# First x tiles rounded on VectorE, and a new order of small work in the last unit of an encoder block

## The edit

- At the start, VectorE and no longer ScalarE makes the hi parts of x tiles 0 and 1 (`tensor_scalar`, the norm's weight as factor); a semaphore of its own, `xv_first`, tells TensorE. ScalarE goes on with the second half of weight piece 0 and with tiles 2 and 3, and squares tiles 0 and 1 after them. VectorE adds the second square after the split of tile 3.
- In the last unit the 16 taps left to it follow a table: 7 in K (three of them between the two halves), 3 in Q, 2 in ZB, 4 in SCORES 0. Before, they were 3, 3, 3, 3 and 4 in K, Q, ZB, SCORES 0 and ZA.
- ScalarE moves the lo products of the last VALUES step before it squares channel blocks 0 to 3; the other squares follow OUT_B's rounding. VectorE subtracts the mean in two halves, one after each VALUES step.
- On VectorE, branch A's LayerNorm and gating work in YB's steps precedes the split of a weight piece. On TensorE the products for the variance stand two k later in YB 3, those for its spread one k earlier in YB 4.

```diff
@@ -326,7 +326,7 @@
         free = {n: sem(f"{n}_free") for n in bank}
         const_ok, hb_ok, vlo_ok, sq_ok, sum_ok, ssq_done, rstd_ok, rv_ok, diag_ok, rb_done = (sem(n) for n in (
             "const_ok", "hb_ok", "vlo_ok", "sq_ok", "sum_ok", "ssq_done", "rstd_ok", "rv_ok", "diag_ok", "rb_done"))
-        xv_hi, xv_lo, xn_ok, h_hi, h_lo = (sem(n) for n in ("xv_hi", "xv_lo", "xn_ok", "h_hi", "h_lo"))
+        xv_first, xv_hi, xv_lo, xn_ok, h_hi, h_lo = (sem(n) for n in ("xv_first", "xv_hi", "xv_lo", "xn_ok", "h_hi", "h_lo"))
         th_ok, dw_ok, tap_ok, csum_ok = (sem(n) for n in ("th_ok", "dw_ok", "tap_ok", "csum_ok"))
         qz_ok, k_hi, k_lo, q_hi, q_lo = (sem(n) for n in ("qz_ok", "k_hi", "k_lo", "q_hi", "q_lo"))
         pad_ok, pt_hi, vs_hi, vs_lo, vlo_moved, part_ok = (sem(n) for n in (
@@ -402,8 +402,11 @@
             if i == 0:
                 steps = iter([(0, k) for k in range(FIRST_TAPS, CONV_STEPS)] + [(1, k) for k in range(FIRST_AHEAD)])
                 return [list(islice(steps, FIRST_COUNTS.get(name, 0))) for name in unit_order(0)]
+            if i == PAIRS - 1:
+                steps = iter([(i, k) for k in range(taps_ahead(i - 1), CONV_STEPS)])
+                return [list(islice(steps, LAST_COUNTS.get(name, 0))) for name in unit_order(i)]
             own = list(range(taps_ahead(i - 1), CONV_STEPS))
-            m = LAST_CONV_END if i == PAIRS - 1 else CONV_END
+            m = CONV_END
             parts = [[(i, k) for k in own[len(own) * s // m:len(own) * (s + 1) // m]] for s in range(m)]
             ahead = range(taps_ahead(i))
             first = max(m, CONV_END + 1)
@@ -415,7 +418,8 @@
             return parts
 
 
-        CONV_END, LAST_CONV_END = 6, 5
+        CONV_END = 6
+        LAST_COUNTS = {("K", PAIRS - 1): 7, ("Q", PAIRS - 1): 3, ("ZB", PAIRS - 1): 2, ("SCORES", 0): 4}
         FIRST_AHEAD, FIRST_TAPS = 12, 10
         FIRST_COUNTS = {("K", 0): 6, ("Q", 0): 4, ("ZB", 0): 2, ("SCORES", 0): 4, ("A", 1): 2, ("SCORES", 2): 4,
                         ("TURN", 0): 2, ("ZA", 0): 2, ("VALUES", 0): 2, ("GA", 0): 2, ("GB", 0): 2, ("VALUES", 2): 2}
@@ -578,6 +582,8 @@
 
                 if k >= 3:
                     act.wait_ge(sum_ok, k - 2)
+                if k < 2:
+                    act.wait_ge(x_in[k], 16)
                 nc.scalar.activation(xsq[:, k % 2, :] if k else sumsq[:, 0:KV], xt[:, k, :], ACT.Square).then_inc(sq_ok, 1)
 
             def split_xv(k):
@@ -683,16 +689,13 @@
             nc.scalar.activation(warm[:, 1:2], half, ACT.Tanh)
             act.wait_ge(w0_in, 16)
             nc.scalar.activation(ws[:, 0, 0, 0:CH], raw[:, 0, 0:CH], ACT.Copy).then_inc(w0_hi, 1)
-            act.wait_ge(ng_in, 16)
-            split_xv(0)
             act.wait_ge(w_in[0], 16)
             nc.scalar.activation(ws[:, 0, 0, CH:D], raw[:, 0, CH:D], ACT.Copy).then_inc(w_hi, 1)
-            split_xv(1)
+            split_xv(2)
             split_hi(1)
+            split_xv(3)
             square_x(0)
-            split_xv(2)
             square_x(1)
-            split_xv(3)
             split_hi(2)
             square_x(2)
             split_xv(4)
@@ -773,10 +776,11 @@
                     step(name, i, pair)
                     if (name, pair, i) == ("VALUES", PAIRS - 1, 0):
                         split_hi(PIECE[("YB", 3)])
+                    if (name, pair, i) == ("VALUES", PAIRS - 1, 2):
 
                         act.wait_ge(dev_ok, 1)
                         nc.scalar.activation(sq[:, 0:4, :], c[:, 0:4, :], ACT.Square).then_inc(dsq_ok, 1)
-                    if (name, pair, i) == ("VALUES", PAIRS - 1, 2):
+                    if (name, i) == ("OUT_B", PAIRS - 1):
                         act.wait_ge(*bank_free("MEAN"))
                         nc.scalar.activation(bank_of("DSQ")[:].rearrange("p (k t) -> p k t", k=2), c[:, 4:6, :],
                                              ACT.Square).then_inc(dsq_ok, 1)
@@ -843,7 +847,12 @@
                                                ALU.add).then_inc(bank_free(what)[0], 1)
 
             def split_xv(k):
-                dve.wait_ge(xv_hi, k + 1)
+                if k < 2:
+                    dve.wait_ge(x_in[k], 16)
+                    nc.vector.tensor_scalar(xv[:, k, 0, :], xt[:, k, :], ng[:, k:k + 1], None, ALU.mult).then_inc(xv_first, 1)
+                    dve.wait_ge(xv_first, k + 1)
+                else:
+                    dve.wait_ge(xv_hi, k - 1)
                 nc.vector.scalar_tensor_tensor(xv[:, k, 1, 0:HALF_ROWS], xt[:, k, WHOLE:KV], ng[:, k:k + 1],
                                                xv[:, k, 0, WHOLE:KV].bitcast(F32), ALU.mult, ALU.subtract)
                 nc.vector.scalar_tensor_tensor(xv[:, k, 1, HALF_ROWS:KV], xt[:, k, 0:WHOLE], ng[:, k:k + 1],
@@ -1034,7 +1043,7 @@
                     swish((name, i), sza[:, i, :], swishes[0])
                 elif name == "K":
                     take_k_lo(i, 0)
-                    if pair == 0:
+                    if pair in (0, PAIRS - 1):
                         taps(ks[:3])
                         ks = ks[3:]
                     take_k_lo(i, 1)
@@ -1074,13 +1083,14 @@
                                                ALU.mult).then_inc(bank_free(("YB", m))[0], 1)
 
             def layernorm(m):
-                if m == -1:
-                    dve.wait_ge(st_done, 1)
-                    for n in range(2):
-                        nc.vector.scalar_tensor_tensor(c[:, fours(n), :],
-                                                       bank_of("MEAN")[:, 0:OWN].unsqueeze(1).to_broadcast([P, 4, OWN]), -1.0 / D,
-                                                       c[:, fours(n), :], ALU.mult, ALU.add).then_inc(
-                                                           bank_free("MEAN")[0] if n else dev_ok, 1)
+                if m < 0:
+                    n = m + 2
+                    if n == 0:
+                        dve.wait_ge(st_done, 1)
+                    nc.vector.scalar_tensor_tensor(c[:, fours(n), :],
+                                                   bank_of("MEAN")[:, 0:OWN].unsqueeze(1).to_broadcast([P, 4, OWN]), -1.0 / D,
+                                                   c[:, fours(n), :], ALU.mult, ALU.add).then_inc(
+                                                       bank_free("MEAN")[0] if n else dev_ok, 1)
                 if m == 0:
 
                     part = bank_of("DSQ")[:].rearrange("p (k t) -> p k t", k=2)
@@ -1114,16 +1124,16 @@
             def two_tiles(q):
                 return bank_of(("TA", q))[:].rearrange("p (k t) -> p k t", k=2)
 
-            LN_AT = [LAST.index(x) for x in (("VALUES", 0), ("OUT_B", PAIRS - 1))]
+            LN_AT = [LAST.index(x) for x in (("VALUES", 0), ("VALUES", 2), ("OUT_B", PAIRS - 1))]
             for n, ((name, i), ks) in enumerate(zip(LAST, taps_at(PAIRS - 1))):
                 step(name, i, PAIRS - 1, ks)
                 if n in LN_AT:
-                    layernorm(LN_AT.index(n) - 1)
+                    layernorm(LN_AT.index(n) - 2)
             for m in range(KT):
                 gate_b(m)
-                split_lo(PIECE[("YB", m)] + LEAD)
                 if m:
                     layernorm(m)
+                split_lo(PIECE[("YB", m)] + LEAD)
             for m in range(KT):
                 dve.wait_ge(g_done, PLAN.index[("YA", m)])
                 b = bank_of(("YA", m))[:, 0:OWN]
@@ -1227,7 +1237,7 @@
             for k in range(KT):
                 p = k // 2
 
-                pe.wait_ge(xv_hi, k + 1)
+                pe.wait_ge(*((xv_first, k + 1) if k < 2 else (xv_hi, k - 1)))
                 if k == KT - 1:
                     token_squares()
                 pe.wait_ge(*((w0_hi, 1) if k == 0 else (w_hi, p + 1)))
@@ -1380,7 +1390,7 @@
             for m in range(3, KT):
                 weights(PIECE[("YB", m)])
                 tile_group(PIECE[("YB", m)], ("YB", m), tb, slice(0, OWN), None, range(KT),
-                           {(3, 2): variances, (4, 4): spread_deviation})
+                           {(3, 4): variances, (4, 3): spread_deviation})
             for m in range(KT):
                 p = PIECE[("YA", m)]
                 weights(p)
```

## The computation

```python
def _layer(x, norm_g, w_in, b_gate, dw_w, dw_b, ln_g, ln_b, w_pw_a, rpb, w_o_b, w_out):
    h = _rmsnorm(x, norm_g)
    proj = h @ w_in
    a_val, a_glu, z_a, q, k, v, z_b, g_logits = jnp.split(proj, ...)
    # branch A: GLU, depthwise convolution of 31 taps, LayerNorm over channels, swish
    y_a = (_conv_module(a_val, a_glu, dw_w, dw_b, ln_g, ln_b) * jax.nn.silu(z_a)) @ w_pw_a
    # branch B: attention on a grid 64 wide, window 8 rows x 16 columns, relative bias
    attn = _neighbourhood_attention(q, k, v, rpb)
    y_b = (attn * jax.nn.silu(z_b)) @ w_o_b
    gates = jax.nn.sigmoid(g_logits + b_gate)
    merged = g_a * y_a + g_b * y_b
    return x + merged @ w_out          # and a final RMSNorm after it
```

## The kernel as it stood

| | before |
|---|---|
| time, median of 3 runs (lowest to highest) | 397.2 us (396.77 to 397.23) |
| profiled execution: its own time | 397.73 us |
| its span (slowest of 8 cores; all 391.8 to 395.9) | 395.9 us |
| TensorE busy | 382.4 us (97%) |
| VectorE / ScalarE / GpSimd busy | 267.8 / 227.1 / 239.6 us |
| chain that ended last: TensorE / VectorE / ScalarE / issue / DMA | 85% / 5% / 4% / 3% / 2% |

### Profiler output for the unedited kernel

One profiled execution on the slowest core, in us unless ns is written; L12 is line 12 of the kernel. 1 busy time (PEld: TensorE's weight loads), 2 busy tenths in 40 slices (PEclk: granted clock), 3 DMA queues, 4 the chain that ended last, 5 costly groups with the idle time before them and its releaser, 6 DMA issues.

```text
span 395.9 us, 7440 instructions; the slowest of 8 cores (391.8 to 395.9 us)
## 1 busy us (share of the span) xinstructions
PE 382.4 (97%) x2768; PEld 365.8 (92%) x2768; DVE 267.8 (68%) x649; ACT 227.1 (57%) x419; POOL 239.6 (61%) x138
## 2 busy tenths in 40 slices
PE   4999999999999999999999999999999999999993
PEld 4788888999999999999999999999999899999882
DVE  0694674887678957858767868677676476755662
ACT  3862565367458548557547647745745756854432
POOL 2248304567966876776776786786776447486301
PEclk9999999999999999999999999999999999999998
DMA  7966425647636535445535544635543343566502
GB/s 186 311 218 191 166 80 166 189 156 209 228 107 188 183 114 168 157 140 161 164 125 159 165 148 144 186 113 155 174 137 108 106 161 108 161 190 207 207 34 106
DMA packets 25283, 63.09 MB, mean 159 GB/s; under 512 B 2720, under 2 KB 9632, under 8 KB 25248
## 3 DMA queue, kind: packets, MB, share of 16 engines
q1 hardware_dynamic: 23504, 59.45, 47.7%
q10 hardware_dynamic: 1744, 3.18, 2.3%
HBM read 59.21 MB, written 3.41 MB: 158 GB/s over the span
## 4 chain that ended last, share of the span: by engine, by line
PE 85%; DVE 5%; ACT 4%; issue 3%; DMA 2%; POOLq 0%; POOL 0%; SPq 0%; DVEq 0%; ACTq 0%
PE pg L1188 60%; PE pg L1196 6%; PE pg L1241 5%; PE pO L1307 3%; PE pa L1292 3%; PE pa L1282 3%; DMA work<-ng 2%; PE pa L1241 1%; PE pC L1196 1%; PE pa L1196 1%; ACT ws L575 1%; DVE pC L873 1%; ACT pa L799 1%; DVE work L1147 0%; PE pa L1206 0%
## 5 line engine op out<-in xcount | busy, mean ns | idle before, releaser
L501 POOL TENSOR_TENSOR ws<-raw,ws 128x1024 fp32r<-128x1024 f32 x82 | 200.5, 2451 | 121.1 <-ACT ws L575 121.0
L1188 PE MATMUL pg<-h,ws 128*128 128x256 f32 (+2 forms) x1920 | 247.6, 288 | 0.6 <-DVE h L1111 0.6
L1188 PEld LDWEIGHTS pg<-h,ws 128*128 128x128 f32 x1920 | 242.7, 190 | 0.9 <-DVE h L1111 0.8
L575 ACT ACTIVATE ws<-raw 128x1024 fp32r<-128x1024 f32 x95 | 99.4, 1051 | 19.7 <-PE pa L1206 7.9
L873 DVE SCALAR_TENSOR_TENSOR pC<-work,pC 128x256 f32<-128x256 f32 x224 | 95.0, 483 | 0.7
L642 ACT ACTIVATE work<-work 128x216 f32<-128x216 f32 (+1 forms) x32 | 16.1, 504 | 18.6 <-DVE work L923 18.6
L1241 PE MATMUL pg<-ws,xg 128*128 128x512 f32 x72 | 22.2, 420 | 3.3 <-ACT xg L585 3.3
L834 DVE TENSOR_TENSOR ws<-raw,ws 128x1024 fp32r<-128x1024 f32 x13 | 17.2, 1323 | 8.6 <-ACT ws L575 8.5
L1196 PE MATMUL pg<-ws,h 128*128 128x512 f32 x96 | 21.9, 389 | 0.0
L1188 PE MATMUL pg<-xg,ws 128*128 128x256 f32 x168 | 21.5, 285 | 0.3 <-DVE xg L959 0.3
L1196 PEld LDWEIGHTS pg<-ws,h 128*128 128x128 f32 x96 | 18.0, 188 | 3.7
(11 more groups left out here) (149 smaller groups left out, 418.6 us busy)
## 6 DMA issues: line engine op xcount, KB each, us to landing
raw<-w SPq DMA_DIRECT2D x95, 512.0 KB, 4.0
work<-v_d SPq DMA_DIRECT2D x48, 60.0 KB
v_d<-work ACTq DMA_DIRECT2D x8, 256.0 KB, 2.2
work<-xt SPq DMA_DIRECT2D x7, 288.0 KB, 10.3
work<-et SPq DMA_DIRECT2D x8, 180.0 KB, 3.7
work<-xo SPq DMA_DIRECT2D x1, 1024.0 KB, 8.8
raw<-w SPq DMA_DIRECT2D x2, 256.0 KB, 7.0
work<-fg SPq DMA_DIRECT2D x1, 512.0 KB, 4.9
```

The costliest lines, as they stand in the source:

```text
L501: nc.gpsimd.tensor_tensor(ws[:, p % NS, 1, :], raw[:, p % NS, :], ws[:, p % NS, 0, :].bitcast(F32), ALU.subtract).then_inc(w_lo[p % NS], 1)
L575: nc.scalar.activation(ws[:, p % NS, 0, :], raw[:, p % NS, :], ACT.Copy).then_inc(w_hi, 1)
L1188: mm = nc.tensor.matmul(out, ws[:, p % NS, wpart, k * P:(k + 1) * P], src[:, k, xpart, cols], start=(k == 0 and xpart == 1), stop=(k == KT ...
```

## Expected

TensorE, busy 97% of the span, was taken to bound the kernel, so only its standstill could be won. Stops 2.0 us plus start 0.3 us, less 0.2 us, gave 397.2 - 2.1 = 395.1 us, range 394.4 to 396.3 us.

## Measured

Run time went down by 0.73%.

| | before | after |
|---|---|---|
| time, median | 397.22 us (396.77 to 398.05, 4 runs) | 394.38 us (393.82 to 394.61, 4 runs) |
| ratio | | 0.9927, 95% interval 0.9906 to 0.9948 |
| span of the slowest core in the profiled run | 395.9 us | 392.6 us |
| A's first product of unit 0 to OUT's first product, all 8 cores | 302.40 to 302.43 us | 299.08 to 299.09 us |
| A's first product of unit 0, first to last core | 60.98 to 65.06 us | 60.51 to 65.13 us |

What follows compares the result with a forecast made beforehand.

Steps and rivals of the forecast that it cites:

- the four stops in and behind the last unit: TensorE's waits for a PSUM bank, branch A's lo part, branch B's last tile and the squares; the change addresses each.
- The four taps in ZA: Last unit, VectorE: they delay the score step some 1.6 us; with them gone TensorE's 0.8 us wait should go wholly.
- the weight split ahead of branch A's work on VectorE: Behind the last unit: branch A's last lo part no longer waits behind it, which should end TensorE's 0.6 us wait.
- the place of the variance's products: Behind the last unit, TensorE: standing two k later, they need not wait for the squares, a wait of 0.3 us.
- The size of the stops, "together 2.0 us": In and behind the last unit: TensorE's four waits, 0.8, 0.6, 0.3 and 0.3 us, together 2.0 us to win.
- The start, 0.3 us: Kernel start: VectorE's rounding of x starts TensorE about 0.4 us earlier; counted as 0.3 us for the low clock.
- the later squares of the x tiles lie off TensorE's path: Kernel start: squaring x tiles later was held to lie off TensorE's path; no size of its own given.
- 0.2 us taken off for work that meets weight splits with little slack: Deduction from the 2.3 us gain, because work moved forward meets weight splits with little slack: 0.2 us.
- The sum: Whole kernel: 2.0 + 0.3 = 2.3 us at most, less 0.2 us, so 397.2 - 2.1 = 395.1 us.

## Looking back

### Why the prediction fell short: a stop of TensorE costs more than its matmuls' idle time

The main cause of the result: every stop of TensorE (a wait in which it stands still) from the last unit to the output is gone, which shortens that stretch from 302.4 to 299.1 us, 3.33 us on each of the 8 cores. With the last unit's part of the change alone the kernel took 393.56 us (ratio 0.9910, interval 0.9875 to 0.9944) and the stretch 299.1 us, with the start's part alone 397.62 us (ratio 1.0009, interval 0.9991 to 1.0027) and 302.4 us.

- **That the four stops in and behind the last unit would end: right, and two of the reasons were tested.** The four taps in ZA no longer stand ahead of the score step, which starts at 309.10 instead of 311.05; the last tile of branch B is ready at 323.6 us (323.15 + 0.41 by VectorE's timeline), where TensorE takes it at 324.41; the third and fourth lo parts of branch A (the wait before had been for the third, and not for the last as the prediction has it) end at 340.4 and 341.8 us, before the four and the six k of YA 0 that precede them (12 and 18 products of 0.12 us from 341.18) are through at 342.6 and 343.3 us. Putting the taps back alone cost 1.29 us, putting the squares ahead of the lo moves again alone 1.26 us. No run put back alone the weight split ahead of branch A's work on VectorE, or the place of the variance's products; that these two orders are needed is argued from the timelines. For the place, moving it two k back was the reason given, and it was not the whole of it: after the change VectorE's sum of the squares is ready at 326.2 us and the products begin at 326.93, and two k (0.72 us) earlier they would have come just as it was ready. With the squares ahead of the moves the sum ended at 327.90 us, and the products, in their later place, still met it (327.95 us).
- **The size of the stops, "together 2.0 us": the step that failed.** The prediction took the idle time of the matmuls' rows: 0.8, 0.6, 0.3 and 0.3 us. The stops cost 3.33 us. The rows of the weight loads had it: 1.0, 0.8, 0.5 and 0.5 us for the same four, and 0.5 us in two more stops before the later transposes, which the matmuls' rows don't list at all. Each of the four is larger by 0.20 to 0.24 us: a stopped run of matmuls is drawn longer at its end, as three transposes with 0.49 us and three with 0.54 us where six in a row take 0.82 us, and that part of the stop counts as busy. The Trainium skill, "Perfetto Trace Analysis", section "Tensor Engine Instruction (MATMUL, LD_WEIGHTS)", states that the end of a matmul in the profile is estimated and not observed. Its section "Identifying the Most-Contended Engine" advises to judge how close TensorE is to its limit by the busy share of the weight loads and not of the matmuls. This trace agrees, with 3.33 us of idle loads beside 3.33 us gained. The idle loads aren't exact for a single stop: the kernels with the taps and with the squares put back listed 1.52 and 1.08 us of them and lost 1.29 and 1.26 us, and that the sums for the whole change agree to a hundredth is in part luck.
- **The start, 0.3 us: wrong, it gave nothing.** The prediction let VectorE's rounding start TensorE 0.4 us earlier and took a part off for slow first products. VectorE took 0.52 us to round a tile (the estimate was 0.39 us), and TensorE's first product began at 9.44 instead of 9.69 us on the slowest core; the norm's weights landed at 8.84 us both times. But the second pass of products then waited for the lo part: VectorE's first subtraction for it took 1.18 us, where the next of the same shape took 0.29 us, and it ended at 10.60 us, just after a weight split of GpSimd (10.52 us). On core 1 of the same execution, where no such split ran beside it, it took 0.28 us.

```profile
9.23 1.29 POOL L542 TENSOR_TENSOR ws<-raw,ws 128x512 fp32r<-128x512 f32 x1 [7.58 <-ACT ws L691]
9.42 1.18 DVE L856 SCALAR_TENSOR_TENSOR xg<-work,xg 128x64 fp32r<-128x64 f32 x1
```

  Nor did the clock rise earlier: the products took 0.43 us each until 14.1 us before the change and until 14.3 us after it, where the record of that core's granted clock begins, at 1.00, and 0.23 us each from there on. So the thirteenth began at 14.65 instead of 14.59 us, and A of the first unit at 65.13 instead of 65.06. Starts of the matmuls on the slowest core, before:

```profile
9.69 1.65 PE L1241 MATMUL pg<-ws,xg 128*128 128x512 f32 x3 [3.34 <-ACT xg L585]
11.14 0.63 PE L1241 MATMUL pa<-ws,xg 128*128 128x512 f32 x1
11.56 1.48 PE L1241 MATMUL pg<-ws,xg 128*128 128x512 f32 x3
12.85 0.63 PE L1241 MATMUL pa<-ws,xg 128*128 128x512 f32 x1
13.27 1.24 PE L1241 MATMUL pg<-ws,xg 128*128 128x512 f32 x3
14.35 0.40 PE L1241 MATMUL pa<-ws,xg 128*128 128x512 f32 x1
```

  and after:

```profile
9.44 1.65 PE L1251 MATMUL pg<-ws,xg 128*128 128x512 f32 x3 [3.10 <-DVE xg L852]
10.89 0.63 PE L1251 MATMUL pa<-ws,xg 128*128 128x512 f32 x1
11.32 1.65 PE L1251 MATMUL pg<-ws,xg 128*128 128x512 f32 x3
12.77 0.63 PE L1251 MATMUL pa<-ws,xg 128*128 128x512 f32 x1
13.19 1.39 PE L1251 MATMUL pg<-ws,xg 128*128 128x512 f32 x3
14.42 0.39 PE L1251 MATMUL pa<-ws,xg 128*128 128x512 f32 x1
```

  The second group of three took 1.65 us after and 1.48 us before: that is the refill behind the wait for the lo part. The lead of 0.25 us at 9.44 has become 0.08 us at 12.77, behind that refill, and a lag of 0.07 us at 14.42, behind the later rise of the clock.
- **That the later squares of the x tiles lie off TensorE's path: wrong on cores that start early.** There TensorE stood for the last sum of squares, 0.2 to 0.6 us on six of the eight cores after the change, and on no core before. It is the start's part that brings this: with it alone four cores stood there for 0.2 to 0.7 us, with the last unit's part alone none. The sum does not come later: on two early cores it ended at 29.77 us before (26.89 + 2.88) and 29.41 us after (26.54 + 2.87), but before, TensorE came to it only at 30.17. TensorE comes earlier now, and meets it. These cores weren't the last to finish, so the time of the whole change doesn't show it.
- **0.2 us taken off for work that meets weight splits with little slack: not needed.** After the change TensorE waits in the last unit and behind it neither for a weight piece nor for the spread of the variance.
- **The sum.** 397.2 - 2.1 = 395.1 us was forecast, 394.38 us measured, just outside the range of 394.4 to 396.3 us. It came that close because the errors offset each other: the stops gave 1.3 us more than counted, the start 0.3 us less. Taking the stops at 3.33 us and the start at 0 would give 393.9 us from the same 397.2; the measured interval of the ratio, 0.9906 to 0.9948, holds it.

### What to carry to other kernels

Read what a stop of TensorE costs in the idle time of its weight loads, not of its matmuls: here 3.3 us against 2.0 us, and the gain was 3.3 us; for one stop, or for one group of stops, the idle loads were off by up to 0.2 us either way. Where stops follow one another, treat them as one chain: taking the first away lets TensorE reach the next wait earlier, so an order that was nearly harmless (0.57 us) becomes worth 1.26 us. Where the start of a core hangs on when its data lands, compare a stretch that begins after it, which here repeats to 0.03 us on eight cores, while four times of the kernel before lie 1.3 us apart (396.77 to 398.05 us).

### What the runs showed of the hardware that was not expected

**A short stop can bring down TensorE's clock, but its length alone does not decide.** In the kernel with the squares of the convolution put back ahead of the lo moves, two cores waited 1.3 us at the start for the sum of the x tiles' squares. Ten products of one column followed, drawn with 1.25 and 1.57 us, and on both cores the granted clock fell in them or at their end, at 32.0 and 31.7 us. On the cores of any run that waited 0.2 to 0.8 us there it stayed at 1.00. But with the last unit's part of the change alone one core stood for 1.80 us up to 15.09 us, for a rounded x tile, and its granted clock stayed at 1.00. What decides is open. Windows of one of the two cores (stretch, its length, TensorE busy, granted clock, DMA share, GB/s):

```profile
33.00:34.00 1.00, 1.00 (x4) 0.50 0.02 8
34.00:35.00 1.00, 1.00 (x3) 0.50 0.00 0
...
38.00:39.00 1.00, 1.00 (x5) 0.76 0.01 4
39.00:40.00 1.00, 1.00 (x6) 1.00 0.00 0
```

A granted clock of 0.50 is the lower level, 1.2 GHz. This core began its first product at 6.00 us, among the first, and reached A of the first unit at 65.0 us, where another core that also began at 6.00 us got there at 60.9. It became the slowest core of its run: a wait that is off the path on most runs took the place of a late start.

**VectorE's last sum of squares takes almost four times as long as the others.** Timeline of the same core, GpSimd, VectorE and TensorE:

```profile
26.77 0.75 DVE L985 TENSOR_TENSOR work<-work 128x576 f32<-128x576 f32 x1
...
27.74 5.21 POOL L505 TENSOR_TENSOR ws<-raw,ws 128x1024 fp32r<-128x1024 f32 x2 [4.50 <-ACT ws L579]
27.89 2.87 DVE L985 TENSOR_TENSOR work<-work 128x576 f32<-128x576 f32 x1
...
30.90 1.57 PE L1232 MATMUL pO<-work 128*128 128x1 f32 x10 [1.25 <-DVE work L985]
```

The same sum takes 0.75 us alone and 2.87 us when it starts just after a weight split of GpSimd, and TensorE's wait ends with it; it did so before the change too (2.88 us), where TensorE came too late to notice. The Trainium skill, "SBUF — State Buffer", section "SBUF: two separate sides", states that an operation of VectorE with two inputs in SBUF and one of GpSimd that reads SBUF exclude each other on a shared pair of ports. This trace agrees in that the sum ends only after GpSimd's first of two splits can be over (27.74 and half of 5.21 us, 30.3 us); no run here moved one of the two away from the other.

**A granted clock of 1.00 can also mean that nothing was recorded.** On the slowest core after the change, products of 128x512 took 0.43 us each at first (10.89 to 11.32 us) and 0.23 us from about 14.4 us on, while the view lists 1.00 for both stretches. The trace has no record of that core's clock before 14.3 us. Core 1 of the same execution has one, and its products took 0.43 us (9.95 to 10.37 us) at 0.50, the lower level, and 0.23 us (12.98 to 13.22 us) at 1.00. Its windows:

```profile
10.00:11.00 1.00, 1.00 (x4) 0.50 0.99 287
11.00:12.00 1.00, 1.00 (x4) 0.50 0.95 288
12.00:13.00 1.00, 1.00 (x5) 0.74 0.97 324
13.00:14.00 1.00, 1.00 (x6) 1.00 1.02 302
```

So the slow first products of the slowest core have the rate of the lower level, whatever the view lists for them.
